# Moments of two token tiles by ScalarE in the layer norms behind the experts

**Profile.** One profiled execution on the slowest core, in us unless ns is written; L12 is line 12 of the kernel. 1 busy time (PEld: TensorE's weight loads), 2 busy tenths in 40 slices (PEclk: granted clock), 3 DMA queues, 4 the chain that ended last, 5 costly groups with the idle time before them and its releaser, 6 DMA issues.

```text
span 1419.1 us, 17988 instructions
## 1 busy us (share of the span) xinstructions
PE 1351.3 (95%) x6622; PEld 707.0 (50%) x6622; DVE 613.7 (43%) x1197; ACT 344.0 (24%) x690; POOL 50.9 (4%) x95
## 2 busy tenths in 40 slices
PE   6989989999999999999999689999999999999994
PEld 4556546444454444454444565444554444544442
DVE  0766266233434333434434674333434334343336
ACT  1633231222222222222222132222222212222221
POOL 6101010000000000000000200000000000000000
PEclk9999989999999999999999879999999999999997
DMA  9421227699899989998998325999899989989961
GB/s 275 119 85 44 78 95 311 247 388 375 352 410 392 389 345 417 381 388 360 411 390 341 117 89 192 367 388 373 361 409 386 389 364 394 387 345 422 387 278 33
DMA packets 72103, 435.53 MB, mean 307 GB/s; under 512 B 12915, under 2 KB 15075, under 8 KB 22016
## 3 DMA queue, kind: packets, MB, share of 16 engines
q1 hardware_dynamic: 69248, 428.13, 75.8%
q0 software_dynamic: 2816, 6.87, 1.6%
HBM read 433.23 MB, written 1.76 MB: 307 GB/s over the span
## 4 chain that ended last, share of the span: by engine, by line
PE 93%; DVE 5%; ACT 1%; issue 1%; DMA 1%; SPq 0%; DVEq 0%
PE bank L882 32%; PE bank L798 19%; PE bank L830 16%; PE bank L824 13%; PE bank L782 3%; PE bank L1201 3%; PE bank L892 1%; PE bank L989 1%; PE bank L952 1%; PE bank L1280 1%; DVE sb_x L1647 1%; DVE sb_x L1643 1%; DVE sb_ln_st L1639 1%; DMA sb_x<-in_x_sample_dram 1%; DVE sb_att L1749 0%
## 5 line engine op out<-in xcount | busy, mean ns | idle before, releaser
L1576 DVE TENSOR_TENSOR sb_x<-sb_x,bank 128x512 f32<-128x512 f32 (+1 forms) x396 | 242.1, 679 | 118.6 <-PE bank L824 118.6
L830 PE MATMUL bank<-sb_wslot,sb_ht 128*64 128x512 f32 x1024 | 231.0, 593 | 0.0
L882 PE MATMUL bank<-sb_wslot,sb_xg_own 128*64 128x512 f32 x1024 | 226.5, 595 | 1.7 <-ACT sb_xg_own L1332 1.7
L882 PE MATMUL bank<-sb_wslot,sb_xt 128*64 128x512 f32 x1024 | 226.8, 595 | 0.0
L1595 DVE TENSOR_TENSOR sb_hh<-sb_sg,bank 128x256 f32<-128x256 f32 x64 | 27.0, 422 | 375.7 <-ACT sb_sg L1356 375.7
L1582 DVE SCALAR_TENSOR_TENSOR sb_yl<-bank,sb_gslot,sb_yh 128x512 fp32r<-128x512 f32 x128 | 96.1, 751 | 162.6 <-ACT sb_yh L1338 162.6
L798 PE MATMUL bank<-sb_pick,sb_xh 128*128 128x512 f32 x432 | 160.9, 401 | 0.0
L824 PE MATMUL bank<-sb_yh,sb_place 128*128 128x512 f32 x396 | 157.5, 398 | 3.3 <-DVE sb_yl L1582 3.3
L1356 ACT ACTIVATE sb_sg<-bank 128x256 f32<-128x256 f32 x64 | 24.6, 384 | 550.1 <-PE bank L882 550.1
L824 PE MATMUL bank<-sb_yl,sb_place 128*128 128x512 f32 x396 | 156.6, 395 | 0.0
L830 PEld LDWEIGHTS bank<-sb_wslot,sb_ht 128*64 128x64 f32 x1024 | 72.8, 137 | 144.5 <-issue 139.3
(11 more groups left out here) (303 smaller groups left out, 1041.7 us busy)
## 6 DMA issues: line engine op xcount, KB each, us to landing
sb_wslot<-in_moe_w_gate_dram SPq DMA_DIRECT2D x64, 2048.0 KB, 8.3
sb_wslot<-in_moe_w_up_dram SPq DMA_DIRECT2D x64, 2048.0 KB, 13.0
sb_wslot<-in_moe_w_down_dram SPq DMA_DIRECT2D x64, 2048.0 KB, 15.4
sb_w_in_hi<-in_w_in_dram SPq DMA_DIRECT2D x2, 2048.0 KB, 14.5
sb_w_in_lo<-in_w_out_dram SPq DMA_DIRECT2D x1, 4096.0 KB, 12.6
sb_w_in_lo<-in_w_in_dram SPq DMA_DIRECT2D x2, 1024.0 KB, 10.9
sb_ln_g<-in_ln_g_dram POOLq DMA_DIRECT2D x4, 512.0 KB, 4.7
sb_ln_b<-in_ln_b_dram POOLq DMA_DIRECT2D x4, 512.0 KB, 6.0
```

The costliest lines, as they stand in the source:

```text
L830: last = pe.matmul(y_b[c][64 * e:64 * e + 64, :], ht[:, k, 64 * e:64 * e + 64], w_down[u][:, e, k * D + c * 512:k * D + (c + 1) * 512], st ...
L882: last = pe.matmul(gu_b[64 * e:64 * e + 64, :], xgt[b][:, k, sl], w_gu[u][:, :, e, k * FE:(k + 1) * FE], start=k == 0, stop=k == DK_SLICES ...
L1576: dve.tensor_tensor(dst, dst, banks.tile[order[f]][0:rows, :], ALU.add).then_inc(s["added"], 1)
```

**Old kernel.**

- time, median of 3 (lowest, highest): 1422.64 us (1417.32, 1425.42)
- profiled execution, its time / its span: 1420.89 us / 1419.1 us
- PE, DVE, ACT, POOL busy: 95%, 43%, 24%, 4% of the span
- mean granted TensorE clock: 0.977
- last row of DVE, end: 1416.08 us
- stretch 778 to 788 us (norm behind layer 0): PE, DVE, ACT busy: 2.36, 9.70, 0.29 us
- stretch 1401 to 1419 us (norm behind layer 1): PE, DVE, ACT busy: 0.16, 14.46, 0.88 us

**Reference program.**

```python
def layer_norm(x, g, b):
    mu = jnp.mean(x, axis=-1, keepdims=True)
    var = jnp.mean(jnp.square(x - mu), axis=-1, keepdims=True)
    return (x - mu) * lax.rsqrt(var + LN_EPS) * g + b

for layer in range(2):
    out = hybrid_mixer(x, ...) if layer == 0 else pool_mixer(x, ...)   # layer 1: trailing means of rows, then a linear map
    x = layer_norm(ALPHA * x + out, ln_g[layer, 0], ln_b[layer, 0])
    ffn = moe_layer(x, ...)          # 64 experts, top 8, and a shared expert
    x = layer_norm(ALPHA * x + ffn, ln_g[layer, 1], ln_b[layer, 1])
```

**Patch.** For the norms behind the experts (odd `n`), tiles 1 and 2 get mean and variance from ScalarE. As soon as a tile's adds are counted, one `Copy` pass with scale -1/D sums to the negated mean, and one `Square` pass with that as its bias sums the squared deviations. Both write their elements to `xt_all`, which nobody reads then. The root divides by D itself. VectorE skips statistics and aggregate there, and adds the negated mean. `var_ready` is counted by the tiles that VectorE still aggregates. Since `xt_all` is written by these passes, GpSimd's clearing of the padding in layer 1 waits for the whole norm (`x_ready` 6), where it waited for tile 0's variance.

```diff
--- before.py
+++ after.py
@@ -291,6 +291,16 @@
 def second(t, half):
 
     return slice(64 * half, 64 * half + 64) if t == 2 else slice(0, P)
+
+
+def by_act(n, t):
+
+    return n % 2 == 1 and t > 0
+
+
+def variances(n, t):
+
+    return sum(1 for m in range(n + 1) for u in range(TILES if m < n else t + 1) if not by_act(m, u))
 
 
 def xt_part(i):
@@ -752,10 +762,8 @@
                     for k in range(2):
                         gp.tensor_tensor(pool_w[:, :, k, :], pool_w[:, :, k, :], pool_s.rearrange("p (g n) -> p g n", g=4), ALU.mult)\
                           .then_inc(s["pool_scaled"], 1)
-                    gp.wait_ge(var_ready, 4)
+                    gp.wait_ge(x_ready, 6)
                     gp.memset(xt[:, :, T_COLS:], 0.0).then_inc(s["init"], 1)
-
-                    gp.wait_ge(x_ready, 6)
                     gp.dma_start(out["prompt_pool_rows"][0], x[TAIL - 15:TAIL, 2, :]).then_inc(stored, 16)
                     e = SAMPLE_ROW + N_DEC
                     gp.dma_start(out["sample_pool_rows"][0], x[e - 15:e, 2, :]).then_inc(stored, 16)
@@ -1367,6 +1375,7 @@
                             hidden_out(i)
                         if m == BODY - 1:
                             high_out(u, i, n)
+            return rounds
 
         @block.scalar
         def _(act):
@@ -1390,7 +1399,7 @@
 
             def ln_sqrt(n, t):
                 rows = ROWS[t]
-                act.wait_ge(var_ready, 3 * n + t + 1)
+                act.wait_ge(var_ready, variances(n, t))
                 act.activation(ln_sd[0:rows, t:t + 1], ln_mv[0:rows, t, 1:2], ACT.Sqrt, bias=eps[0:rows, 0:1]).then_inc(sd_ready, 1)
 
             copy_xt(0, range(0, 5, 2))
@@ -1552,10 +1561,26 @@
                 for b in range(2):
                     ins = act.activation(sh_sg[:, b, :], banks.full(act, ("sg", l, b))[:, 0:T_COLS], ACT.Silu)
                     ins.then_inc(banks.empty_sem(("sg", l, b)), 1)
-                act_experts(act, l)
+                rounds = act_experts(act, l)
                 warm(ACT.Sqrt)
-                for t in range(TILES):
-                    ln_sqrt(2 * l + 1, t)
+
+                def moments(t):
+                    rows = ROWS[t]
+                    mean, var = ln_mv[0:rows, t, 0:1], ln_mv[0:rows, t, 1:2]
+                    act.wait_ge(s["added"], FILLS * PAIRS * rounds + 2 * t + 3)
+                    step(act.activation(xt_all[0:rows, 0:D], x[0:rows, t, :], ACT.Copy, scale=-1.0 / D, accum_out=mean))
+                    step(act.activation(xt_all[0:rows, 0:D], x[0:rows, t, :], ACT.Square, bias=mean, accum_out=var))
+
+                def root(t):
+                    rows = ROWS[t]
+                    act.activation(ln_sd[0:rows, t:t + 1], ln_mv[0:rows, t, 1:2], ACT.Sqrt, scale=1.0 / D,
+                                   bias=eps[0:rows, 0:1]).then_inc(sd_ready, 1)
+
+                moments(1)
+                ln_sqrt(2 * l + 1, 0)
+                root(1)
+                moments(2)
+                root(2)
 
 
         def dve_experts(dve, l, spread_weights, pick_slots):
@@ -1635,6 +1660,14 @@
                     rows = ROWS[t]
                     before(t, rows)
                     xr = x[0:rows, t, :]
+                    if by_act(n, t):
+                        dve.wait_ge(sd_ready, 3 * n + t + 1)
+                        step(dve.scalar_tensor_tensor(out=xr, in0=xr, scalar=ln_mv[0:rows, t, 0:1], in1=ln_g[0:rows, :],
+                                                      op0=ALU.add, op1=ALU.mult))
+                        step(dve.reciprocal(ln_rs[0:rows, t:t + 1], ln_sd[0:rows, t:t + 1]))
+                        step(dve.scalar_tensor_tensor(out=xr, in0=xr, scalar=ln_rs[0:rows, t:t + 1], in1=ln_b[0:rows, :],
+                                                      op0=ALU.mult, op1=ALU.add), x_ready)
+                        continue
                     for c in range(2):
                         step(dve.bn_stats(ln_st[0:rows, t, c, :], x[0:rows, t, c * 512:(c + 1) * 512]))
                     step(dve.bn_aggr(ln_mv[0:rows, t, :], ln_st[0:rows, t, :, :].rearrange("p a b -> p (a b)")), var_ready)
```

**Effect.** The kernel needs nearly the same time, 0.36% less.

The changed kernel takes 1416.23 us (median of 11 runs, 1412.24 to 1419.07); the kernel before, timed beside it, 1422.67 us (11 runs, 1417.32 to 1425.42). The ratio is 0.9964, 95% interval 0.995 to 0.9978: 3 to 7 us faster (5.1 us by the ratio, 6.4 us between the medians). The profiled execution took 1416.05 us and spans 1413.9 us.

What follows compares the result with a forecast made beforehand. At the end VectorE's three norm tiles run one after another with nothing hiding them; between the layers TensorE takes over tile by tile. 3.4 + 0.7 + 0.2 = 4.3 us off 1422.64 us gives 1418.3 us, range 1413.5 to 1422.5 us.

Steps and rivals of the forecast that it cites:

- 3.4 us at the end: Last norm, nothing hiding it: VectorE sheds 1.70 us a tile for tiles 1 and 2, 3.4 us, all on the path.
- 0.2 us by moving the clearing: Tile 0's first pass behind layer 0, 2.94 us beside GpSimd: moving the clearing may give up to 0.5 us, counted 0.2 us.
- ScalarE keeps up: Last norm: two passes take at most 2.95 us; tile 1's moments end by 1404.25 us, tile 2's passes near 1407.5 us.
- The way to the slower side: Table loads between passes and tile 0's root, plus second-layer weight-stream loss, give 1430 us; slower by over 0.5%: chance 0.04.
- 0.7 us of the 1.70 us counts: Between the layers TensorE, busy with tile 0, waited only 0.69 us for tile 1, so only 0.7 us is saved.

**Why the prediction held, and which step missed.**

The forecast was 1418.3 us, 4.3 us less, from three terms: 3.4 us at the end, 0.7 us behind layer 0, 0.2 us by moving the clearing. The time measured was 1416.23 us, inside the range of 1413.5 to 1422.5 us, and 2 us below the point. The medians differ by 6.4 us, the ratio gives 5.1 us.

- **Main cause: the norm at the end.** The forecast took statistics and aggregate of two tiles, 1.70 us each, off a chain in which VectorE works alone. It held: from the last add to VectorE's last row the time falls from 13.55 to 10.19 us, 3.36 us, and every trace taken with this norm on ScalarE has 10.18 or 10.19 us there, every one without it 13.55 to 13.57 us. With the last norm changed alone the kernel took 1415.12 us beside 1420.94 us, and in a second version (with the clearing moved as well) 1418.01 us beside 1422.27 us: both faster clear of noise, by more than 3.4 us at the median.

- **ScalarE keeps up.** The forecast gave two passes of ScalarE over a tile at most 2.95 us, nearer 2.5 us; they took 2.43 us, and tile 1's were over before tile 0's root was wanted. Worked out by the Trainium skill (ScalarE: Activation LUTs, "What ACT_TABLE_LOAD costs"), which puts an ACTIVATE at 186 ns plus 0.833 ns an element, with about 93 ns more for an operand given as a pointer, the two passes would be 1.04 and 1.13 us, an estimate; the trace agrees with 1.06 and 1.15 us. The accumulator read takes 0.19 us more behind each, less an overlap of 0.09 us.

- **No table load.** The way to the slower side was that Square would need another table than Sqrt. No load stands between the passes and the roots; the only one is the old one ahead of the norm (1395.38 us, 1.28 us). Nor did the second layer lose time on its weight stream, as that way supposed: its expert loop took 522.94 us before and 523.00 us after. The Trainium skill (ScalarE: Activation LUTs, "Table sets: the hidden batching unit") says that cheap functions such as copy stand in every set; for Copy this trace agrees. It also shows Square running with Sqrt's table in place.

- **The step that missed: "0.7 us of the 1.70 us counts" behind layer 0.** Behind layer 0 TensorE takes over each tile as its norm ends. The forecast read its wait from a TensorE at half clock: there its matmuls for tile 0 took 3.75 us and it waited only 0.69 us for tile 1. At full clock they take 2.02 us. With extra matmuls in TensorE's pause, which held the clock in both kernels, the wait for tile 1 falls from 2.43 us to 0.72 us, 1.71 us, and the stretch between the layers by 1.55 us. So the term was mis-sized: it is about 1.6 us at full clock. The 0.7 us at half clock is read off the wait alone, and no pair of traces shows it. With the norm behind layer 0 alone changed the kernel took 1419.93 us beside 1420.94 us (ratio 0.9982 to 1.0006, at most 2.6 us faster), which holds both. One trace of that kernel hints at more than either: the clock fell where it fell before, but came back 3.4 us sooner, and the stretch took 94.93 us instead of 97.86 us. Whether the change brings the clock back sooner was not tested.

- **The clearing of the padding: 0.2 us forecast, nothing found.** VectorE's first pass over tile 0 behind layer 0 is held up (2.94 us before, 2.50 us after, where the same pass takes 1.28 us in the last norm) by GpSimd's products and not by the clearing: it ends 1.08 us after the row of these products ends whether the clearing follows at once (products to 785.32 us, pass to 786.40 us) or not (788.00 and 789.08 us after the change). The Trainium skill (SBUF — State Buffer, "SBUF: two separate sides") describes an exclusive lock between a VectorE operation with two SBUF inputs and a GpSimd operation, the latter only if it reads SBUF; a clearing reads nothing, and the trace agrees.

- **What the forecast left out: the clock between the layers.** In the two profiled executions the stretch from the last add of layer 0 to the expert loop of layer 1 took 97.86 us before and 92.87 us after. A difference of that size needs no change there: with the old norm behind layer 0 and only the last one changed it took 91.86 us in one trace and 97.66 us in the other, with the granted clock of the window from 783 to 798 us at 0.77 and 0.54. In the second of these and in the kernel before, the clock fell to the lower level about 1 us after the last add and came back about 15 us after it; in the first and in the changed kernel it fell 2.5 to 2.6 us after the last add and came back 9.4 us after it. The Trainium skill (TensorE: Matmul & The Clock Gate, "Part 1: The HAM clock gate") says that the point of transition depends on the phase that the first matmul meets, so that it differs between runs of one kernel. The recorded clocks agree: 30 runs of the kernel before have a mean clock from 0.973 to 0.984.

The sum by traces is 3.36 us at the end and 0.7 to 1.6 us behind layer 0, 4.1 to 5.0 us, of which 0.4 us are given back outside the span (the time stands 2.17 us above the span after, 1.78 us before, means of 11 and 30 runs; with either norm changed alone it stays at 1.78 to 1.80 us, and why was not tested): 3.7 to 4.6 us. That lies in the measured interval of 3 to 7 us.

What is left over is the excess in the runs with the last norm alone: 5.8 and 4.3 us by medians for 3.4 us in the trace. The traces place it ahead of the last adds, where those programs do what the old one does (but for the clearing in the second), and where single traces differ by several microseconds: the part ahead of layer 0's expert loop alone took from 258.80 to 263.92 us. The clock goes with it. Each timed run has its mean granted TensorE clock on record. The seven runs with the median of 1415.12 us all have 0.982 to 0.984, where 3 of the 30 beside them reach 0.982; and over the 45 runs of the kernel before whose clock was recorded, 0.001 more of mean clock goes with 0.7 us less. The means of the two groups, 0.983 and 0.978, are 0.005 apart. The shorter end accounts for 0.001 of that, as TensorE stands at half clock there. By estimate the other 0.004 is worth 2.8 us, and with the 3.4 us of the end that makes 6.2 us, which is what the means of the times differ by. For the second version the same estimate gives 5.1 us, and the means differ by 4.5 us. So the excess goes with the clock; this is a correlation over timed runs, and no run was made to test it. Whether such a program meets a better phase of the clock on average, or whether these few runs were lucky, was not settled, and the same holds for what the changed kernel has above its sum (its 11 runs have 0.979 to 0.982).

**What to carry to other kernels.**

Where a chain on one engine has nothing beside it, move whole steps of it to an idle engine that can begin earlier, and the time comes off nearly one for one (3.36 us for 3.40 us here). Where another engine takes over tile by tile, read its wait together with its clock: the faster it ran here, the longer it had waited, and the more of the saving reached it. And before a difference of a stretch in two traces is put down to a change, look at a stretch that the change does not touch, and at the granted clock in both, of the traces and of all timed runs.

**What the runs showed of the hardware.**

- The same code between the expert loops of the two layers took 91.86 to 97.86 us, in step with the granted clock (0.81 and 0.53 in the window from 817 to 835 us); the part ahead of layer 0's expert loop, unchanged in all nine kernels, took 258.80 to 263.92 us. The expert loops took 522.92 to 523.00 us in all traces that were cut.
- Work put into TensorE's pauses (28 and 16 instructions, the 28 ending 1.3 to 1.4 us before the real work) held the clock at 1.00 through the first matmuls of layer 1's pooling mixer, but the clock fell later all the same (0.77 and 0.72 from 817 to 835 us, in the kernel before and the changed one), and the time did not improve: 1417.56 us beside 1416.23 us for the changed kernel without it, in separate sets of runs.
- A float32 matmul of 256 columns appears as two instructions of about 0.22 us each, start to start, at the upper clock (56 in 12.25 us).
- A VectorE pass with two SBUF inputs, 1.28 us alone, took 2.48 to 2.94 us beside GpSimd's products in all nine traces, and ended 1.08 to 1.09 us after them.
- A ScalarE pass over 64 partitions costs as much as one over 128 (1.04 and 1.06 us).
